# Four unused padding tiles taken out of SBUF in a two-block transformer kernel

## The chip, the cores and the metric

The kernel runs on one core of a Trainium2 chip. Its time is the device time of one execution in microseconds (us), and lower is better. A profile is one execution recorded by the hardware profiler. TensorE is PE in it (PEld for its weight loads), VectorE is DVE, ScalarE is ACT, GpSimd is POOL and SyncE is SP.

## The reference

256 tokens of width 1024 go through two different transformer blocks, two layers each, all in float32:

```python
def first_block(...):                      # two layers
    x = layer_norm(x, emb_ln_g, emb_ln_b)
    for l in range(DEPTH):
        h = hybrid_mixer(x, w_in[l], ...)              # 3 mixers, gates, 3 branch products, w_mix_out
        x = layer_norm(alpha * x + h, ...)
        h = memory_cross_attention(x, mem, xa_q[l], xa_kv[l], xa_o[l])
        x = layer_norm(alpha * x + h, ...)
        h = conv_ffn(x, ffn_w_in[l], ...)              # 1024 -> 2 x 2816 -> 1024
        x = layer_norm(alpha * x + h, ...)
def second_block(...):                     # two layers
    for l in range(DEPTH):
        x = x + 0.5 * swiglu(rms_norm_2(x, ffn1_norm[l]), ...)   # 1024 -> 2 x 2816 -> 1024
        h = rms_norm_2(x, mix_norm[l]) @ w_in[l]
        ...                                            # pooling, two attentions, a 31-tap convolution
        x = x + mix @ w_out[l]
        x = x + 0.5 * swiglu(rms_norm_2(x, ffn2_norm[l]), ...)
    return rms_norm_2(x, final_norm)
```

## The kernel before

Every weight matrix is cut into chunks of 128 partitions x 2048 elements (1 MB). There are 336 of them, and two more loads bring the memory tokens. A chunk is loaded by SP into a ring of three buffers, `raw`; ACT rounds it into `whi` (line 750), and DVE writes the rest of the value, `raw - whi`, into `wlo` (line 1350; POOL does so for eleven chunks, line 724). Activations are kept in the same two parts: the residual stream is `x`, its parts are `xh` and `xl`. The parts of the feed-forward's inner activations are `fh` and `fl`; those of the second block's mixers are `zh` and `zl`; `yh`/`yl`, `mh`/`ml`, `oh`/`ol` and `memh`/`meml` are those of the first block's branches, merged branches, cross attention and memory.

All weight products go through the helper `mm` (line 1022). Each product of a 128 x 128 piece of a weight with 256 columns is three matmuls, in the order high x high, high weight x low activation, low weight x high activation. A chunk so takes 48 matmuls of 256 columns. In `product`, kinds F, B and O have the weight stationary (loaded into the array) and the activation moving; kind T, which few chunks have, turns this round. In a row of the profile the moving operand is named first: `accM<-xh,whi` streams `xh` over `whi`, `accM<-whi,xh` streams `whi` over `xh`. The small matmuls of norms and attention have plain float32 operands and the same helper.

A feed-forward has 11 pairs of chunks that take `xh`/`xl` (written to `scoreP`, or to `turnP` and `outP` in odd pairs) and 11 that take `fh`/`fl` (written to `accM`): 33 chunks, 1584 matmuls. There are six feed-forwards, one in each layer of the first block and two in each layer of the second.

The order of the work is written out in `plan()`; engines are synchronised by semaphores only. No scheduler and no pool of buffers is involved.

SBUF tiles are taken by the helper `sb` in the order in which the code names them. A tile's place in a partition follows from the sizes of the tiles ahead of it, each begun at a multiple of 32 bytes; `ExitStack`s that are closed give their space to tiles named after them. `raw`, `whi` and `wlo` have 24,576 bytes of a partition each, `x`, `xh` and `xl` 8,192 each: all multiples of 512. So it makes sense to speak of a tile's place modulo 512 bytes, counted from the place of `whi` (the places of `raw`, `wlo` and `x` are then 0 too). Four tiles are named and never read or written: `_lead` (48 elements, 192 bytes) ahead of `xh`, `_trail` (80 elements, 320 bytes) behind `xl`, `_lead_f` (120 elements, 480 bytes) ahead of `fh`, and `_lead_z` (96 elements, 384 bytes) ahead of `zh`. Slices of these tiles that a matmul takes begin at multiples of 512 or 1024 bytes within the tile, so that a tile's place modulo 512 is that of all its operands.

Of the kernel before, what the change touches and what calls it, by code (L numbers as in the profile page):

```python
# [22 lines left out]
P = 128  # L23
# [231 lines left out]
def kernel_program(nc, xT, memT, consts, consts2, pos, par1, par2, bias, W, out):  # L255
# [3 lines left out]
    with ctx:  # L259
        def sb(name, shape, dt=F32, where=ctx):  # L260
            return where.enter_context(nc.sbuf_tensor(name, shape, dt))
# [6 lines left out]
        whi = sb("whi", [P, RING, CH], F32R)  # L268
        wlo = sb("wlo", [P, RING, CH], F32R)
        x = sb("x", [P, KT, S])  # L270
        _lead = sb("lead", [P, 48])
        xh = sb("xh", [P, KT, S], F32R)
        xl = sb("xl", [P, KT, S], F32R)
        _trail = sb("trail", [P, 80])
        c0 = sb("c0", [P, NC0])
        ones = sb("ones", [P, P])
        par = sb("par", [P, NP1])
# [66 lines left out]
        ff = ExitStack()  # L344
# [2 lines left out]
        fa = sb("fa", [P, 512], where=ff)  # L347
        fth = sb("fth", [P, 512], where=ff)
        fp = sb("fp", [P, 512], where=ff)
        _lead_f = sb("lead_f", [P, 120], where=ff)  # L350
        fh = sb("fh", [P, 2, 2, S], F32R, ff)
        fl = sb("fl", [P, 2, 2, S], F32R, ff)

# [11 lines left out]
        sgm = sb("sgm", [P, 512], where=ff)  # L365
        yc = sb("yc", [P, 2, S], where=ff)
        yc2 = sb("yc2", [P, 2, S], where=ff)
        _lead_z = sb("lead_z", [P, 96], where=ff)
        zh = sb("zh", [P, KT, S], F32R, ff)
        zl = sb("zl", [P, KT, S], F32R, ff)  # L370
        ff.close()
# [1560 lines left out]
```

How the kernel before makes its waits and increments, by code:

```python
    def claim(self, pe, signal, key):  # L93
        if self.reader is not None:
            pe.wait_ge(self.reader[0].sem, self.reader[0].at(self.reader[1]))
        self.reader = (signal, key)
# [341 lines left out]
        def await_split(engine, c):  # L438
            signal = pool_lo if c in by_pool else split_lo
            engine.wait_ge(signal.sem, signal.at(c))
# [12 lines left out]
        def await_chunk(engine, c):  # L453
            signal, key = finished(c)
            engine.wait_ge(signal.sem, signal.at(key))
# [1 line left out]
        def await_x(engine, n, b):  # L457
            if n in ended:
                engine.wait_ge(resid.sem, resid.at((n, b)))
            elif n == 0:
                engine.wait_ge(x_in[b], 16)
            else:
                engine.wait_ge(xnew.sem, xnew.at((END1, b)))
# [166 lines left out]
        @block.sync  # L631
# [5 lines left out]
            for c in chunks:  # L637
                r = c["c"] % RING
                if c["c"] >= RING:
                    await_split(sp, c["c"] - RING)
                src = memT if c["kind"] == "M" else W[c["p"]]
                sp.dma_start(raw[:, r, :], src).then_inc(landed[r], 16)
                for n in wins:
                    if c["c"] == by_role["dq", hs[n]["l"]][0]["c"] + 12 + hs[n]["j"]:
                        if nbias >= 3:
                            sp.wait_ge(biased.sem, biased.at(wins[nbias - 3]))
                        sp.dma_start(biasr[:, nbias % 3, :, :], bias[nbias]).then_inc(bias_in[nbias % 3], 16)
                        nbias += 1
            for b in range(NB):
```

## Time and profile before

| | us |
|---|---|
| median of 3 runs | 2300.04 |
| lowest, highest | 2292.75, 2300.78 |
| time of the profiled execution | 2300.04 |
| its span, first to last instruction | 2298.2 |
| TensorE busy (share of the span) | 2162.8 (94%) |
| VectorE busy | 1441.8 (63%) |
| ScalarE busy | 1044.7 (45%) |
| GpSimd busy | 164.5 (7%) |
| mean granted TensorE clock | 0.968 |

The profiled execution's time is 1.8 us more than its span, and it is the median itself. Busy shares of different engines overlap in time. A matmul's start is measured and its end modelled, so how fast matmuls follow each other is read from the length of a stretch and the number of matmuls in it, not from the mean duration of one, which is longer than the distance between two starts.

### The profile page before, as it was taken

Reading aid. Unit: us, or ns where it says so; the run is one execution under the profiler, and the core shown is the slowest. Engines: PE = TensorE matmul, PEld = TensorE weight load, DVE = VectorE, ACT = ScalarE, POOL = GpSimd, SP = SyncE. Lnnn points to the kernel's source line nnn. Section 1 sums busy time; section 2 is a strip of 40 time slices with the busy share of each in tenths; the row PEclk is TensorE's granted clock in tenths of the full one; section 3 lists DMA queues with packets and bytes.
Section 4 is the critical chain, followed back from the end, with each engine's and each line's share of the span. In section 5 each row is a group of like instructions: output and inputs, shape, how many; then the busy total and the mean of one; then the engine's idle time right before and its main releaser. Section 6 shows DMA issues by size and latency. Waiting matters only on the chain.

```text
span 2298.2 us, 39542 instructions
## 1 busy us (share of the span) xinstructions
PE 2162.8 (94%) x17460; PEld 2104.8 (92%) x17460; DVE 1441.8 (63%) x1616; ACT 1044.7 (45%) x1250; POOL 164.5 (7%) x109
## 2 busy tenths in 40 slices
PE   7999999899899999989998999779999999779998
PEld 7999999899889999989998999669999999769997
DVE  5665554676666556457776656947566566945655
ACT  5554454444445445445444434534444444633443
POOL 0000010100100001010000000501000000500000
PEclk8999999999999999999998999989999999989999
DMA  5444543345434454445553554314554554213542
GB/s 195 162 151 180 202 158 140 130 183 184 150 136 177 160 189 150 165 156 193 193 184 113 187 191 152 113 55 168 201 187 163 202 183 165 105 61 112 204 181 91
DMA packets 52857, 366.07 MB, mean 159 GB/s; under 512 B 5904, under 2 KB 5904, under 8 KB 9296
## 3 DMA queue, kind: packets, MB, share of 16 engines
q1 hardware_dynamic: 52272, 361.21, 43.6%
q8 instruction: 138, 2.26, 0.4%
q0 software_dynamic: 416, 2.35, 0.3%
q14 instruction: 31, 0.25, 0.0%
HBM read 362.49 MB, written 1.05 MB: 158 GB/s over the span
## 4 chain that ended last, share of the span: by engine, by line
PE 77%; DVE 10%; issue 10%; ACT 3%; POOL 0%; DMA 0%; POOLq 0%; ACTq 0%; DVEq 0%
PE accM L1022 44%; PE scoreP L1022 16%; PE outP L1022 8%; PE turnP L1022 7%; DVE wlo L1350 2%; PE turnP L1209 1%; DVE xl L1368 1%; DVE yc L1726 1%; ACT whi L750 1%; ACT ew L931 1%; PE outP L1236 0%; DVE acc L1383 0%; DVE cen L1428 0%; DVE cen L1434 0%; DVE mrs L1668 0%
## 5 line engine op out<-in xcount | busy, mean ns | idle before, releaser
L1350 DVE TENSOR_TENSOR wlo<-raw,whi 128x2048 fp32r<-128x2048 f32 x325 | 749.6, 2307 | 412.2 <-ACT whi L750 410.9
L750 ACT ACTIVATE whi<-raw 128x2048 fp32r<-128x2048 f32 x336 | 640.1, 1909 | 243.8 <-PE accM L1022 155.6
L1022 PE MATMUL accM<-xh,whi 128*128 128x256 f32 x1152 | 339.7, 295 | 16.1 <-DVE xl L1448 10.4
L1022 PE MATMUL scoreP<-xh,whi 128*128 128x256 f32 x1152 | 326.9, 284 | 17.6 <-DVE xl L1448 9.2
L1022 PE MATMUL accM<-xl,whi 128*128 128x256 f32 x1152 | 326.5, 283 | 0.0
L1022 PE MATMUL accM<-xh,wlo 128*128 128x256 f32 x1152 | 326.1, 283 | 0.0
L1022 PE MATMUL scoreP<-xl,whi 128*128 128x256 f32 x1152 | 324.8, 282 | 0.0
L1022 PE MATMUL scoreP<-xh,wlo 128*128 128x256 f32 x1152 | 324.6, 282 | 0.0
L1022 PE MATMUL accM<-fh,whi 128*128 128x256 f32 x1056 | 295.0, 279 | 0.0
L1022 PE MATMUL accM<-fl,whi 128*128 128x256 f32 x1056 | 295.0, 279 | 0.0
L1022 PE MATMUL accM<-fh,wlo 128*128 128x256 f32 x1056 | 295.0, 279 | 0.0
L1022 PEld LDWEIGHTS accM<-xh,whi 128*128 128x128 f32 x1152 | 222.0, 193 | 26.5 <-issue 26.0
L1022 PEld LDWEIGHTS scoreP<-xh,whi 128*128 128x128 f32 x1152 | 221.2, 192 | 19.2 <-issue 18.5
L1022 PEld LDWEIGHTS accM<-xl,whi 128*128 128x128 f32 x1152 | 222.1, 193 | 2.1 <-issue 1.9
L1022 PEld LDWEIGHTS accM<-xh,wlo 128*128 128x128 f32 x1152 | 223.6, 194 | 0.0
L1022 PEld LDWEIGHTS scoreP<-xl,whi 128*128 128x128 f32 x1152 | 220.9, 192 | 0.2
L1022 PEld LDWEIGHTS scoreP<-xh,wlo 128*128 128x128 f32 x1152 | 219.5, 191 | 0.0
L1022 PEld LDWEIGHTS accM<-fh,whi 128*128 128x128 f32 x1056 | 199.7, 189 | 0.0
L1022 PEld LDWEIGHTS accM<-fl,whi 128*128 128x128 f32 x1056 | 199.7, 189 | 0.0
L1022 PEld LDWEIGHTS accM<-fh,wlo 128*128 128x128 f32 x1056 | 198.2, 188 | 0.0
L724 POOL TENSOR_TENSOR wlo<-raw,whi 128x2048 fp32r<-128x2048 f32 x11 | 50.7, 4606 | 1366.0 <-ACT whi L750 1366.0
L1022 PE MATMUL turnP<-xh,whi 128*128 128x256 f32 x480 | 134.1, 279 | 0.0
(269 smaller groups left out, 4505.1 us busy)
## 6 DMA issues: line engine op xcount, KB each, us to landing
raw<-in_W SPq DMA_DIRECT2D x336, 1024.0 KB, 4.8
biasr<-in_bias SPq DMA_DIRECT2D x16, 256.0 KB, 2.6
raw<-in_memT SPq DMA_DIRECT2D x2, 1024.0 KB, 4.8
cc<-in_consts POOLq DMA_DIRECT2D x1, 1536.0 KB, 7.0
x<-in_xT SPq DMA_DIRECT2D x4, 256.0 KB, 4.7
out<-x SPq DMA_DIRECT2D x4, 256.0 KB, 2.5
c<-in_consts SPq DMA_DIRECT2D x1, 464.5 KB, 6.6
par<-in_par POOLq DMA_DIRECT2D x2, 203.5 KB, 3.8
```

The costliest lines, as they stand in the source:

```text
L724: nc.gpsimd.tensor_tensor(wlo[:, slot(chunks[n]), :], raw[:, n % RING, :], whi[:, slot(chunks[n]), :].bitcast(F32), ALU.subtract)\
L750: nc.scalar.activation(whi[:, slot(c), :], raw[:, n % RING, :], ACT.Copy).then_inc(split_hi.sem, 1)
L931: ins = nc.scalar.activation(ew[:, e0 + i, :], src, ACT.Exp, bias=negmax[:, e0 + i:e0 + i + 1], scale=scale, accum_out=rsum[:, s0 + i:s0 + ...
L1022: return nc.tensor.matmul(dst, a, b, start=start, stop=stop, skip_group_check=True)
L1209: ins = nc.tensor.transpose(turnP[:, k * S + t * P:k * S + (t + 1) * P], src[t][:, k * P:(k + 1) * P], ident)
L1350: v.tensor_tensor(wlo[:, slot(c), :], raw[:, n % RING, :], whi[:, slot(c), :].bitcast(F32), ALU.subtract).then_inc(split_lo.sem, 1)
L1368: ins = v.scalar_tensor_tensor(xl[:, k, :], x[:, k, :], gain(n, k), xh[:, k, :].bitcast(F32), ALU.mult, ALU.subtract)
L1726: ins = v.scalar_tensor_tensor(yc[:, m, :], src, w, yc[:, m, :], ALU.mult, ALU.add)
```

## The change

The four unused tiles are no longer allocated. Nothing else is changed: every engine has the same instructions with the same operands and waits, in the same order as before. Only addresses move.

```diff
         x = sb("x", [P, KT, S])
-        _lead = sb("lead", [P, 48])
         xh = sb("xh", [P, KT, S], F32R)
         xl = sb("xl", [P, KT, S], F32R)
-        _trail = sb("trail", [P, 80])
         c0 = sb("c0", [P, NC0])
...
         fp = sb("fp", [P, 512], where=ff)
-        _lead_f = sb("lead_f", [P, 120], where=ff)
         fh = sb("fh", [P, 2, 2, S], F32R, ff)
         fl = sb("fl", [P, 2, 2, S], F32R, ff)
...
         yc2 = sb("yc2", [P, 2, S], where=ff)
-        _lead_z = sb("lead_z", [P, 96], where=ff)
         zh = sb("zh", [P, KT, S], F32R, ff)
         zl = sb("zl", [P, KT, S], F32R, ff)
```

Places modulo 512 bytes, counted from `whi`:

| tiles | before | after |
|---|---|---|
| `raw`, `whi`, `wlo`, `x`, `c0` | 0 | 0 |
| `xh`, `xl` | 192 | 0 |
| `fh`, `fl` | 192 | 224 |
| `zh`, `zl` | 320 | 480 |
| `yh`, `yl`, `mh`, `ml`, `oh`, `ol`, `memh`, `meml`, `eT`, `kx`, `qx`, `vx`, `va`, `vb`, `ew`, `wd` | 192 | 192 |
| `ones` | 160 | 160 |

## Rows read from the trace of the kernel before

**Rows 1.** The page: busy time of an engine, shares of the chain that ended last.

```profile
span 2298.2 us, 39542 instructions
PE 2162.8 (94%) x17460; PEld 2104.8 (92%) x17460; DVE 1441.8 (63%) x1616; ACT 1044.7 (45%) x1250; POOL 164.5 (7%) x109
PE 77%; DVE 10%; issue 10%; ACT 3%; POOL 0%; DMA 0%; POOLq 0%; ACTq 0%; DVEq 0%
```

**Rows 2.** Windows inside the six feed-forwards: start:end, length, busy time (instructions).

```profile
core 0: us, PE busy (x) PEld busy (x) DVE busy (x) ACT busy (x) POOL busy (x), PEclk, DMA share, GB/s
425.00:600.00 175.00, 175.00 (x1488) 175.00 (x1487) 121.13 (x133) 82.78 (x75) 0.00 (x0) 1.00 0.51 187
1024.00:1190.00 166.00, 166.00 (x1467) 166.00 (x1466) 119.22 (x128) 80.49 (x73) 0.00 (x0) 1.00 0.55 197
1240.00:1400.00 160.00, 160.00 (x1361) 160.00 (x1360) 105.05 (x100) 67.81 (x52) 0.00 (x0) 1.00 0.53 191
1580.00:1740.00 160.00, 160.00 (x1414) 160.00 (x1414) 103.87 (x85) 68.54 (x52) 0.00 (x0) 1.00 0.57 199
1760.00:1925.00 165.00, 165.00 (x1402) 165.00 (x1403) 101.45 (x82) 69.25 (x51) 0.00 (x0) 1.00 0.52 190
2110.00:2260.00 150.00, 150.00 (x1275) 150.00 (x1275) 94.82 (x76) 63.91 (x47) 0.00 (x0) 1.00 0.53 190
```

**Rows 3.** The chain in order of time, pieces in feed-forwards: start, length, matmuls.

```profile
447.69 11.31 PE scoreP L1022 x96
459.00 5.65 PE accM L1022 x48
...
1045.96 10.88 PE scoreP L1022 x96
1056.84 5.44 PE accM L1022 x48
```

**Rows 4.** Weight loads of the first feed-forward, 425:600: busy, mean ns.

```profile
L1022 PEld LDWEIGHTS scoreP<-xh,whi 128*128 128x128 f32 x175 | 33.6, 192 | 0.0
L1022 PEld LDWEIGHTS scoreP<-xl,whi 128*128 128x128 f32 x176 | 33.0, 188 | 0.0
```

**Rows 5.** The same of the second feed-forward, 1024:1190.

```profile
L1022 PEld LDWEIGHTS scoreP<-xh,whi 128*128 128x128 f32 x176 | 33.0, 188 | 0.0
```

**Rows 6.** The same of the third, 1240:1400.

```profile
L1022 PEld LDWEIGHTS scoreP<-xl,whi 128*128 128x128 f32 x160 | 30.7, 192 | 0.0
L1022 PEld LDWEIGHTS scoreP<-xh,whi 128*128 128x128 f32 x160 | 30.0, 188 | 0.0
```

**Rows 7.** The same of the first block's branches, 200:260.

```profile
L1022 PEld LDWEIGHTS accM<-yh,wlo 128*128 128x128 f32 x75 | 14.4, 192 | 0.0
L1022 PEld LDWEIGHTS accM<-yh,whi 128*128 128x128 f32 x74 | 13.9, 188 | 0.0
```

**Rows 8.** Small float32 weight loads by tile: duration ns min/median/max, first and last start.

```profile
L1022 PEld LDWEIGHTS accM<-vx,eT x32: 187/190/190, 347.7 to 963.1; 128*128 128x128 f32 x32
L1022 PEld LDWEIGHTS turnP<-x,ones x112: 186/190/337, 4.9 to 1201.3; 128*128 128x128 f32 x112
```

**Rows 9.** Their matmuls, in the same form.

```profile
L1022 PE MATMUL accM<-vx,eT x32: 378/379/379, 347.8 to 963.3; 128*128 128x256 f32 x32
L1022 PE MATMUL turnP<-x,ones x112: 377/379/765, 4.9 to 1201.5; 128*128 128x256 f32 x112
```

**Rows 10.** Groups of DVE and ACT: busy us, mean ns, idle time before and its releaser.

```profile
L1350 DVE TENSOR_TENSOR wlo<-raw,whi 128x2048 fp32r<-128x2048 f32 x325 | 749.6, 2307 | 412.2 <-ACT whi L750 410.9
L1346 DVE TENSOR_TENSOR meml<-raw,memh 128x2048 fp32r<-128x2048 f32 x2 | 4.6, 2284 | 0.0
L1593 DVE SCALAR_TENSOR_TENSOR fl<-fp,fh 128x512 fp32r<-128x512 f32 x66 | 45.4, 687 | 17.5 <-ACT fh L906 17.5
L1448 DVE TENSOR_TENSOR xl<-x,xh 128x512 fp32r<-128x512 f32 x6 | 4.1, 684 | 0.0
L750 ACT ACTIVATE whi<-raw 128x2048 fp32r<-128x2048 f32 x336 | 640.1, 1909 | 243.8 <-PE accM L1022 155.6
```

## The prediction

> **What bounds the kernel now.** I read the page's engine line and chain first, then the windows of the six feed-forwards, then the chain in order of time, then weight loads by tile. TensorE is busy for 2162.8 of 2298.2 us, and 77% of the chain that ended last is its matmuls [rows 1]. In the windows inside the feed-forwards TensorE is busy for the whole length at full granted clock, with VectorE and ScalarE at 60 to 75% and 40 to 50% [rows 2]. So there the only thing that sets the time is how fast one matmul follows another.
>
> That pace has two values. The length of each window over its number of matmuls gives 117.6, 113.2, 117.6, 113.2, 117.7 and 117.6 ns (a matmul or two that lie across an edge are counted too many) [rows 2]. The chain gives it without that error: 96 matmuls in 11.31 us are 117.8 ns each in the first feed-forward, 96 in 10.88 us are 113.3 ns in the second. Within one feed-forward the matmuls that stream `xh` and `xl` and those that stream `fh` and `fl` have the same pace: 48 of the latter take 5.65 us in the first (117.7 ns) and 5.44 us in the second (113.3 ns) [rows 3]. Call them the slow and the quick pace. Four feed-forwards ran at the slow one, the first, third, fifth and sixth; two at the quick one. Each keeps its pace through its 33 chunks, and the windows cover most of each.
>
> The difference is worth 1584 x (11.31 - 10.88) / 96 = 7.1 us for a feed-forward. The three runs before lie at 2292.75, 2300.04 and 2300.78 us; the lowest is 7.3 us below the median. That is the size of one feed-forward at the other pace, though no trace of that run shows it.
>
> **What the change does, part by part.** It removes no instruction and no wait and adds none. It moves addresses, and the cost of that can only be in how long an access takes.
>
> *Tiles that move by 512 bytes* (`c0` to `otok`, and those of the first block behind them) keep their place modulo 512 against the weights, and I cost them at nothing; whoever holds that a larger period matters has no row here for or against it.
>
> *`xh` and `xl` move from 192 to 0*, the place of the weights. They are the operands of most products, and in the feed-forwards the load of the next weight piece runs while `xh` or `xl` streams. If TensorE's two reads disturbed each other when they begin at the same place, it would show here. The trace has pairs of operands at the same place: `eT` is stationary and `vx` moving, both at 192. Such a load takes 190 ns in the median and such a matmul 379 ns. With `ones` at 160 stationary and `x` at 0 moving they take 190 and 379 ns as well [rows 8, 9]. So at difference 0 and at difference 160 both are equal to the nanosecond. Two doubts remain. These matmuls are plain float32, and they stream more slowly than the three-part products: 379 ns against the 276 to 281 of the others, so a small delay could hide. And the loads are compared, but not in the tight alternation of the feed-forwards.
>
> A second reading speaks against addresses as the cause of the slow pace. In the first feed-forward the loads for `xh,whi` take 192 ns and all others 188 [rows 4]; in the third it is the load for `xl,whi` that takes 192, and `xh,whi` has 188 [rows 6]; in the branches, also at the slow pace, it is the load for `yh,wlo` [rows 7]. At the quick pace all have 188 [rows 5]. The tiles and their places are the same in the first, second and third feed-forward. So one load in three is long in the slow pace, but any of the three can be the long one, and the same addresses run without it. It looks like a rhythm in which loads and matmuls lock when a stage starts, and not like two particular addresses that clash. What it costs: at least 0, if the places do not matter. At most, by the nearest rows, what the slow pace costs against the quick one wherever the kernel now has the quick one (the slower rival below). I take 0, the value of the rows at difference 0.
>
> The Trainium skill ("SBUF — State Buffer", section "Who interferes with whom") gives TensorE two SBUF read ports of its own, one for the moving operand and one for the weight load, and states that "PE and ACT never wait on anyone". By it the places are free, and the sum stays at 0; by the rival below it would be +24 us. The equal loads of rows 8 agree with the rule; the two paces of rows 3 show that something in that alternation still costs 4.5 ns a matmul that the ports as described do not explain.
>
> *`fh` and `fl` move from 192 to 224, `zh` and `zl` from 320 to 480.* Both now start at an odd multiple of 32 bytes. `ones` does so already and its load and matmul are the unremarkable ones above [rows 8, 9]. I take 0; bounds as for `xh`, but for a third of the feed-forwards' matmuls at most, 528 in each of six, at 4.5 ns 14 us in all for `fh`, less where they already run at the slow pace.
>
> *VectorE and ScalarE.* VectorE reads `raw` and `whi` at difference 0 for 2307 ns, and `raw` and `memh` at difference 192 for 2284 ns: 1% [rows 10]. If all of this were the place, the writing of `xl` (684 ns for 512 elements, `x` with `xh`, now at difference 0) would grow by 7 ns. A norm has four such steps at most and there are fewer than twenty norms, so under 0.6 us, and POOL does part of them beside other work. `fl<-fp,fh` takes 687 ns with `fp` at 224 and `fh` at 192, the same as 684 for the other pair of places [rows 10]; it ends at difference 0. Nothing in ScalarE's rows can be compared by place; it idles 243.8 us ahead of its largest group [rows 10], and this idle time hides a few ns an instruction. I take 0 for all of it. If that cover were gone, one nanosecond on each of the 336 `whi` activations would be 0.3 us.
>
> *Sum.* 2300.0 (the profiled execution: span 2298.2 and 1.8 around it, which is also the median) + 0 = 2300 us. Its own uncertainty is the pace at which each stage happens to start: one feed-forward more or less gives 2293 to 2307.
>
> **The rivals.**
>
> *Slower: the same place holds TensorE at the slow pace.* The load of the next weight piece begins within a few ns of the matmul that streams `xh` (both are busy throughout, rows 2). With both at place 0 the first reads would meet each time, and the quick pace could not be reached or held. Then the second and fourth feed-forwards, now quick, cost 2 x 7.1 = 14.2 us more. Outside the feed-forwards there are 336 x 48 - 6 x 1584 = 6624 weight matmuls, worth 6624 x 4.48 ns = 29.7 us between all quick and all slow; if a third of them are quick now, as of the feed-forwards, that is 9.9 us. Together 24.1: 2324 us. It decides as soon as both quick feed-forwards are lost, since 14.2 is already more than 0.5%. For it: something costs 4.5 ns a matmul in most of this kernel, and most of its matmuls use `xh` and `xl`. Against it: the slow pace exists with the places apart, and the loads at difference 0 are not longer. A pace slower still than 117.8 ns is possible under it, but no row has one.
>
> *Faster: the new places let the rhythm fall out quick.* If the paces depend on small timing at the start of a stage, moved addresses may change it. Two of the four slow feed-forwards going quick, with their share of the rest (29.7 / 6 x 2 = 9.9), give 2300 - 14.2 - 9.9 = 2276; two alone 2286. All quick would be 2300 - 4 x 7.1 - 19.8 = 2252 us. For it: two feed-forwards show the quick pace with the same tiles. Against it: nothing in the rows links a place to the quick pace.
>
> *The change does nothing because no places differ.* `xh` begins at the end of `x` and its place follows from sizes in the code, so this can't be; but `mh`, `oh`, `yh` and `memh` keep their place, and only products of `xh`, `fh` and `zh` can react.
>
> **How the numbers follow.** No change, with one feed-forward's play either way: 0.44. Slow pace fixed or worse: 0.35, nearly as much, because the rows at difference 0 are of slower matmuls than those that count. Faster by two feed-forwards or more: 0.17. The remaining 0.04 is shared by redraws in which the stages merely fall otherwise, half each way. About 0.5%, 11.5 us, is what a measurement of this kernel can tell from no change. That gives faster 0.19, same 0.44, slower 0.37. The likeliest case is 2300 us, its own range 2293 to 2307. The range that holds 8 in 10 has to take in the slower case at 2324 with some play above it, one feed-forward's 7 us, and of the faster ones the edge: 2283 to 2331 us.
>
> **What would show it.** If places do not matter: windows inside the six feed-forwards again at 113.3 or 117.8 ns, in whatever order, with both paces present; loads of 188 and 192 ns; VectorE's 2307 and 684 ns unchanged. The slower rival: all six feed-forwards at 117.8 ns or more, the branches and `mh` products, which do not use `xh`, still at either pace. The faster one: more than two feed-forwards at 113.3. I would be wrong in kind if a pace appeared that neither of these is, above all if within one feed-forward the matmuls on `xh` and those on `fh` had different paces, which they never have now; or if the time came from VectorE or ScalarE.

## The result, and the profile after

The changed kernel takes 2331.6 us (median of 4 runs, 2329.7 to 2339.9), the kernel before, run beside it, 2296.4 (4 runs, 2282.8 to 2300.8). The ratio is 1.0176, with a 95% interval of 1.0154 to 1.0199: slower by 35 us, where no change was forecast. It is the ratio of means and takes in 30 executions of the changed kernel (2326.9 to 2339.9, mean 2334.6), so it is not that of the two medians; a 31st, in a slower state of the chip at a mean granted clock of 0.829, took 2457.1 us and is left out.

Below is the page of the changed kernel, the lines that answer to [rows 1] and, of DVE, to [rows 10].

```profile
span 2331.4 us, 39542 instructions
PE 2199.6 (94%) x17460; PEld 2140.3 (92%) x17460; DVE 1442.1 (62%) x1616; ACT 1042.6 (45%) x1250; POOL 163.8 (7%) x109
L1346 DVE TENSOR_TENSOR wlo<-raw,whi 128x2048 fp32r<-128x2048 f32 x325 | 748.5, 2303 | 428.6 <-ACT whi L746 428.4
```

The span grew by 33.1 us and TensorE's busy time by 36.8. VectorE's is the same to 0.3 us, ScalarE's is 2.1 us less. So the time is in TensorE. Windows inside the six feed-forwards of the changed kernel (columns as in [rows 2]):

```profile
430.00:605.00 175.00, 175.00 (x1468) 175.00 (x1467) 119.81 (x129) 81.61 (x75) 0.00 (x0) 1.00 0.51 183
1035.00:1200.00 165.00, 165.00 (x1384) 165.00 (x1383) 111.21 (x119) 76.81 (x70) 0.00 (x0) 1.00 0.53 190
1260.00:1420.00 160.00, 160.00 (x1343) 160.00 (x1342) 102.94 (x100) 67.53 (x51) 0.00 (x0) 1.00 0.52 191
1608.00:1770.00 162.00, 162.00 (x1360) 162.00 (x1359) 99.53 (x81) 64.84 (x49) 0.00 (x0) 1.00 0.53 189
1795.00:1960.00 165.00, 164.90 (x1382) 164.73 (x1382) 100.49 (x83) 67.30 (x51) 0.24 (x1) 1.00 0.52 188
2140.00:2290.00 150.00, 150.00 (x1259) 150.00 (x1258) 92.13 (x74) 62.82 (x47) 0.00 (x0) 1.00 0.52 184
```

Length over matmuls is 119.1 to 119.4 ns in all six, at full granted clock. Before, it was 117.6 in four of them and 113.2 in two [rows 2]. The chain in order of time splits this by operand (start us, length us, what; `scoreP`, `turnP` and `outP` take `xh` and `xl`, `accM` takes `fh` and `fl`), for the first feed-forward and the second:

```profile
441.48 5.76 PE outP L1018 x48
447.24 5.68 PE accM L1018 x48
452.92 11.51 PE scoreP L1018 x96
...
1057.49 11.51 PE scoreP L1018 x96
1068.99 5.68 PE accM L1018 x48
```

96 matmuls in 11.51 us are 119.9 ns, 48 in 5.76 are 120.0; 48 of `fh` and `fl` in 5.68 are 118.3. Before, both sorts had one pace, 117.8 or 113.3 [rows 3]. Two paces now stand side by side within one feed-forward, in all six, and neither occurred before. The weight loads of the first feed-forward answer to [rows 4]:

```profile
L1018 PEld LDWEIGHTS scoreP<-xh,wlo 128*128 128x128 f32 x176 | 33.7, 192 | 0.0
L1018 PEld LDWEIGHTS scoreP<-xl,whi 128*128 128x128 f32 x175 | 33.6, 192 | 0.0
L1018 PEld LDWEIGHTS scoreP<-xh,whi 128*128 128x128 f32 x175 | 33.5, 192 | 0.0
L1018 PEld LDWEIGHTS accM<-fh,whi 128*128 128x128 f32 x154 | 29.0, 188 | 0.0
```

The 192 ns that one load in three had now stand at all three. A quick feed-forward becomes (1056 x 6.6 + 528 x 5.0) ns = 9.6 us longer, a slow one (1056 x 2.1 + 528 x 0.5) = 2.5 us: 2 x 9.6 + 4 x 2.5 = 29.2 us of the span's 33.1. Outside them the products slow down likewise. The order of the matmuls is the same in both traces, so their starts can be compared one by one: those that are followed within 130 ns in both take 41.3 us longer in all (`xh` and `xl` 34.4, `fh` and `fl` 6.5, all others together 0.4, since the branches' `yh` and `yl` went the other way, from 117.8 to 113.5). All other distances together are 7.3 us shorter. The largest part of that is in the mixers of the second block's second layer, shown here by windows over the same 974 matmuls, in the kernel before and then in the changed one:

```profile
1925.80:2102.50 176.70, 144.19 (x974) 130.66 (x973) 115.74 (x156) 81.67 (x142) 42.89 (x24) 0.87 0.27 96
```

```profile
1964.00:2133.30 169.30, 136.99 (x974) 125.11 (x974) 114.96 (x156) 81.27 (x142) 42.90 (x24) 0.92 0.28 100
```

They take 7.4 us less in the changed kernel, at a mean granted clock of 0.92 instead of 0.87. In the first layer's mixers it went the other way (1446.8 to 1561.2 at 0.87, 1468.8 to 1588.5 at 0.83: 5.3 us more). TensorE pauses often in these stages, and they run partly at the lower clock. Nothing shows that the change moves that one way or the other, and it makes a single pair of traces uncertain by some us.

The other engines have no part in it. In the changed kernel the distance behind a matmul on `xh` or `xl` is 119.9 ns on average both where VectorE, ScalarE and GpSimd are all idle (866 matmuls) and where at least one is busy (8626).

### The profile page after: what moved, and what is told of

Same layout as the page of the kernel before. It is cut to its first block, busy times and chain, and to the rows that moved or that the text cites. A ratio compares the mean times of both kernels' runs of the same rounds, so it can differ in the third digit from the quotient of the medians.

```text
span 2331.4 us, 39542 instructions
## 1 busy us (share of the span) xinstructions
PE 2199.6 (94%) x17460; PEld 2140.3 (92%) x17460; DVE 1442.1 (62%) x1616; ACT 1042.6 (45%) x1250; POOL 163.8 (7%) x109
## 4 chain that ended last, share of the span: by engine, by line
PE 78%; issue 9%; DVE 9%; ACT 3%; POOL 0%; DMA 0%; POOLq 0%; ACTq 0%; DVEq 0%
PE accM L1018 44%; PE scoreP L1018 17%; PE outP L1018 9%; PE turnP L1018 8%; DVE wlo L1346 1%; PE turnP L1205 1%; DVE xl L1364 1%; DVE yc L1722 1%; ACT ew L927 1%; ACT whi L746 1%; PE outP L1232 0%; ACT xh L759 0%; DVE cen L1424 0%; DVE cen L1430 0%; DVE rraw L1639 0%
## 5 line engine op out<-in xcount | busy, mean ns | idle before, releaser
L1346 DVE TENSOR_TENSOR wlo<-raw,whi 128x2048 fp32r<-128x2048 f32 x325 | 748.5, 2303 | 428.6 <-ACT whi L746 428.4
L1018 PEld LDWEIGHTS scoreP<-xh,wlo 128*128 128x128 f32 x1152 | 224.4, 195 | 0.0
L1018 PE MATMUL outP<-xh,whi 128*128 128x256 f32 x480 | 135.8, 283 | 0.0
```

The source lines that it names most:

```text
L1018: return nc.tensor.matmul(dst, a, b, start=start, stop=stop, skip_group_check=True)
L1346: v.tensor_tensor(wlo[:, slot(c), :], raw[:, n % RING, :], whi[:, slot(c), :].bitcast(F32), ALU.subtract).then_inc(split_lo.sem, 1)
```

## The experiments

Each kernel below is the changed kernel with other places. They were timed in five groups, each on another chip and with the kernel before beside it, so ratios compare better than times of different groups do. Where no range is given, a kernel was executed once. A place counts from `whi`, as in the table ahead of the prediction. Where a place off the 32-byte grid was wanted, the two halves of a pair were cut out of one tile behind a few unused elements:

```diff
-        xh = sb("xh", [P, KT, S], F32R)
-        xl = sb("xl", [P, KT, S], F32R)
+        xp = sb("xp", [P, 4 + 2 * KT * S], F32R)
+        xh, xl = (xp[:, 4 + i * KT * S:4 + (i + 1) * KT * S].rearrange("p (k s) -> p k s", k=KT)
+                  for i in range(2))
```

This is called "x by 16 inside" below (4 elements are 16 bytes), and likewise for f (`fq`), for w (`whi` and `wlo` in `wp`) and for the others. Paces are means over all matmuls of an operand that start less than 130 ns behind the one before; where two values are given, they are those that blocks of twelve matmuls keep to. The first question was which of the three moves costs the time.

### Only the padding around x put back

```diff
         x = sb("x", [P, KT, S])
+        _lead = sb("lead", [P, 48])
         xh = sb("xh", [P, KT, S], F32R)
         xl = sb("xl", [P, KT, S], F32R)
+        _trail = sb("trail", [P, 80])
```

> Only the two tiles around xh and xl are put back: xh and xl at place 192 (modulo 512 bytes, counted from whi), fh/fl at 224 and zh/zl at 480 as in the changed kernel. Theory D (each matmul's pace follows from the difference of place between the operand that streams and the weight piece that is loaded meanwhile): matmuls on xh and xl leave 120.0 ns and run at 113.3 or 117.8 ns, those on fh stay near 118.3 ns. If the products on fh throw the rhythm out of the quick pace each time, xh runs at 117.8 and the kernel takes about 2316 us; if not, 2290 to 2310 us. Theory S (what counts is only how the rhythm starts in a stage, addresses act through that): paces as in before, 113.3 or 117.8 for both xh and fh. Theory R (one relation alone, that of xh, matters): as before, 2296 us, with fh at 113.3 or 117.8.

Measured: 2288.0 us (10 runs, 2282.4 to 2294.0), 0.9986 of the kernel before (0.9961 to 1.0010). The whole loss is gone. The chain of its first feed-forward:

```profile
438.18 5.44 PE outP L1020 x48
443.62 5.67 PE accM L1020 x48
449.29 10.91 PE scoreP L1020 x96
460.21 5.67 PE accM L1020 x48
465.88 5.47 PE turnP L1020 x48
```

`fh` and `fl` at 224 keep their 118.1 ns, as in the changed kernel. But `xh` and `xl` at 192 are at 113.3 in this feed-forward, which ran at 117.8 before, and nearly everywhere else (mean 114.6, before 116.2). Against the profiled execution of before, with its four slow feed-forwards, that is 6.1 us more on `fh` and `fl` and 14.7 less on `xh` and `xl`, by the starts of the same matmuls in both traces; the span, 2280.9, is 17.3 us less, so some 9 of them lie elsewhere (the mean granted clock is 0.972 here, 0.968 there).

### Only the padding of f and z put back

```diff
+        _lead_f = sb("lead_f", [P, 120], where=ff)
         fh = sb("fh", [P, 2, 2, S], F32R, ff)
...
+        _lead_z = sb("lead_z", [P, 96], where=ff)
         zh = sb("zh", [P, KT, S], F32R, ff)
```

> Only the tiles ahead of fh and zh are put back: fh/fl at 192 and zh/zl at 320 as before, xh and xl at 0 as in the changed kernel. Theory D: matmuls on xh stay at 120.0 ns, those on fh leave 118.3 for 113.3 or 117.8; with 113.3, as the branches behind xh in the changed kernel, 3168 x 5.0 ns = 16 us less than the changed kernel, about 2316 us; with 117.8, 2330 us. Theory R: as the changed kernel, 2332 us. Theory S: no fixed 120.0 ns.

Measured: 2323.1 us (2321.0 to 2325.7), 1.0153 (1.0108 to 1.0197). Nearly all of the loss stands, and it is that of `xh` and `xl` at place 0:

```profile
447.81 5.46 PE accM L1020 x48
453.26 11.50 PE scoreP L1020 x96
464.77 5.46 PE accM L1020 x48
```

119.8 ns on `xh` and `xl`, and `fh` and `fl` at 192 now at the quick pace between them (113.7 ns). So f at 192 is quick where x beside it is slow: the two do not share one pace, as they seemed to in [rows 3]. The 16 us that the expectation gave f against the changed kernel are 14.8 by the starts; the time came out at 2323 and not 2316, as 4.9 us more than there went by where the matmuls do not follow each other closely.

### x at 64, and everything moved by 64

```diff
+        _lead = sb("lead", [P, 16])
         xh = sb("xh", [P, KT, S], F32R)
```

> 64 bytes ahead of xh and nothing else: xh/xl at 64, yh, mh, oh and memh at 256, fh/fl at 288, zh/zl at 32. If the paces repeat every 128 bytes: xh as at 192 (113.3 or 117.8 ns), yh, mh, oh and memh as at 0 (120.0), fh and zh (32 modulo 128) unknown. If they repeat every 256 bytes: xh at 64 as zh was at 320 (117.7), yh as at 0 (120.0). If every 512 bytes: none of these need be seen before. If all that matters is being at the very same place: xh, yh, fh and zh all off 120.0.

Measured: 2310.4 us. Behind `xh` everything moves as well: y, m, o and mem to 256, f to 288, z to 32.

```profile
442.46 5.65 PE outP L1019 x48
448.11 5.60 PE accM L1019 x48
453.71 11.31 PE scoreP L1019 x96
465.02 5.76 PE accM L1019 x48
470.78 5.44 PE turnP L1019 x48
476.22 5.44 PE outP L1019 x48
```

At 64, x has again the two paces, 113.3 and 117.8. One sees it change over: 11.31 us for 96 matmuls ahead of an `f` chunk, 5.44 for 48 behind it. The chunk between them takes 5.76 us, and the later ones 5.61 (116.7 ns and a transition). And `yh`, `mh`, `oh` and `memh` at 256 run at 120.0 (`x` at 0 in the changed kernel has the same), where they had 113.3 or 117.8 at 192.

The second kernel has one 64-byte tile ahead of `raw`, so that weights and activations move together:

```diff
+        _pad_a = sb("pad_a", [P, 16])
         raw = sb("raw", [P, RING, CH])
```

> 64 bytes ahead of raw: every tile of the changed kernel moves by 64 bytes, all differences of place are as in the changed kernel (xh 0, fh 224, zh 480, yh 192). Theory D: paces as in the changed kernel, xh 120.0 ns, fh 118.3, branches 113.3 or 117.8, about 2332 us. Theory A (what counts is where an operand begins in SBUF, not the difference): xh begins where e3 has it and has the pace it has there; the time differs from the changed kernel's wherever e3's does.

Measured: 2329.7 us, x at 120.0, f at 118.3, z at 118.2, y at 113.3, each as in the changed kernel. So it is the place relative to another tile that counts, not where anything begins by itself. That this tile is the weights' and not `raw`, which has the same place in all kernels with the weights on the grid, needs a kernel that takes the two apart (the one with weights, x and f all off the grid, below).

### The halves of x at two places

```diff
+        _lead = sb("lead", [P, 16])
         xh = sb("xh", [P, KT, S], F32R)
+        _lead_l = sb("lead_l", [P, 16])
         xl = sb("xl", [P, KT, S], F32R)
...
+        _lead_f = sb("lead_f", [P, 24], where=ff)
```

with f by 16 inside as well. In these two and in the next two kernels I took places modulo 128 where modulo 256 is right (shown further down): what the expectations call 0 for `xl` is 128, and what they call 80, 48, 16 and 112 for f is 208, 176, 144 and 112.

> xh at 64 and xl at 0 (places modulo 128 bytes from whi), fh/fl at 80, yh and mh at 64, zh at 96. While xh streams, a whi piece is loaded; while xl streams, a wlo piece. Theory D per pair (each matmul waits by the difference of place of its own pair): the pace on x is a mixture, the matmul on xl 120 ns and those on xh 113.3 or 117.8, mean 115.5 to 118.5. Theory L (one lasting rhythm, set by the worst pair): 120.0 for all three. fh at 80: between its values at 64 (113.3 or 117.8) and 96 (118.3) if places below 32 bytes matter; 118.3 or 113.3/117.8 exactly if only a coarser grain does. About 2310 us by the first, 2325 by the second.

Measured: 2331.0 us; `xh` at 64, `xl` at 128. f (208) has 119.0 ns.

```profile
1266.32 11.32 PE scoreP L1022 x96
1277.64 5.72 PE accM L1022 x48
1283.35 5.66 PE turnP L1022 x48
```

x has a mean of 117.9 here, as in the slow pace, but made up otherwise, by the starts in nanoseconds: a matmul on `xl` is followed after 115.3 ns, one on `xh` over `whi` after 118.3, one on `xh` over `wlo` after 120.0, and so on in every triple. So the cost differs from one matmul to the next, and `xh` at 64 has neither of the two paces that it has there when `xl` is at 64 too.

```diff
+        _lead_l = sb("lead_l", [P, 16])
         xl = sb("xl", [P, KT, S], F32R)
+        _trail = sb("trail", [P, 16])
...
+        _lead_f = sb("lead_f", [P, 16], where=ff)
```

with f by 16 inside:

> The other way round: xh at 0 and xl at 64, fh/fl at 48, yh and mh at 64, zh at 64. Theory D per pair: two of three matmuls on x at 120, the one on xl at 113.3 or 117.8, mean 117.8 to 119.3, about 2322 us. Theory L: 120.0, 2328 us. fh at 48: between 116.7 (at 32) and 113.3 or 117.8 (at 64), or one of them exactly.

Measured: 2332.0 us; `xh` at 0, `xl` at 64, x in blocks of 117.8 and 120.0 (mean 118.4), f (176) 119.1. Both times lie above what was expected (at most 2325 and 2328 us): f is slower at 208 and 176 than was taken.

### Other places: 48, 80, 112, 144

```diff
+        _lead = sb("lead", [P, 16])
...
+        _trail = sb("trail", [P, 8])
...
+        _lead_f = sb("lead_f", [P, 8], where=ff)
```

with x and f by 16 inside:

> xh/xl at 80, fh/fl at 16, zh at 32, yh at 64 (modulo 128). If the grain is finer than 32 bytes: x between its values at 64 and 96, f between 120.0 (at 0) and 116.7 (at 32). If the grain is 32 bytes: x as at 64 (113.3 or 117.8), f as at 0 (120.0). z at 32: 116.7 as fh had at 32.

Measured: 2331.3 us; x at 80 has 119.7 (120.0 and 118.3), f at 144 115.1 (116.7 and 113.3).

```diff
+        _lead = sb("lead", [P, 8])
...
+        _trail = sb("trail", [P, 16])
```

with x and f by 16 inside:

> xh/xl at 48, fh/fl at 112, zh at 0, yh at 64 (modulo 128). If the grain is finer than 32 bytes: x between 116.7 (at 32) and its values at 64, f between 118.3 (at 96) and 120.0 (at 0). If it is 32 bytes: x as at 32 (116.7), f as at 96 (118.3). z at 0: 120.0.

Measured: 2303.5 us; x at 48 has 118.3, f at 112 mostly 113.3 (mean 114.2). In the chain, `accM` now has nearly the quick pace (5.48 to 5.50 us for 48) while x beside it has 5.68 (118.3 ns):

```profile
440.42 5.68 PE outP L1022 x48
446.10 5.50 PE accM L1022 x48
451.60 11.36 PE scoreP L1022 x96
462.96 5.48 PE accM L1022 x48
```

The quick pace seemed to hold by itself at 112.

### The weights off the grid

```diff
-        whi = sb("whi", [P, RING, CH], F32R)
-        wlo = sb("wlo", [P, RING, CH], F32R)
+        wp = sb("wp", [P, 4 + 2 * RING * CH], F32R)
...
+        _lead = sb("lead", [P, 24])
...
+        _trail = sb("trail", [P, 16])
...
+        _lead_f = sb("lead_f", [P, 24], where=ff)
```

This was meant as the cheap way to bring all activations to 112: w by 16 inside, rather than everything else. It puts x, y, m, o and mem at 112 modulo 256, but f and z at 240.

> Every pair of activation (x, f, z, y, m, o, mem) and weight at 112 modulo 128 bytes, where fh mostly ran at 113.3 ns in e8. If 112 is a place with the quick pace alone: all weight matmuls at 113.3 to 114.2 ns, 16128 x (116.3 - 113.3 to 114.2) = 34 to 48 us less than the kernel before: 2250 to 2262 us. If e8's 113.3 came from what ran just ahead of fh (x at 48) and not from the place: paces of 116 to 120 and 2295 to 2345 us.

Measured: 2338.8 us (2335.7 to 2343.7), 1.0193 (1.0154 to 1.0232). The 2250 to 2262 of the expectation missed by over 75 us.

```profile
472.62 5.76 PE turnP L1022 x48
478.38 5.76 PE outP L1022 x48
484.14 5.68 PE accM L1022 x48
```

x and y, both at 112, run at 119.6 and 120.0 ns, not at 113.3. Two more with the weights off the grid went along. The first has w by 16 inside and no `_lead` (x at 16, f at 144 modulo 256):

```diff
+        wp = sb("wp", [P, 4 + 2 * RING * CH], F32R)
...
+        _trail = sb("trail", [P, 16])
...
+        _lead_f = sb("lead_f", [P, 24], where=ff)
```

> Every such pair at 16 modulo 128, where fh had 113.3 and 116.7 ns in about equal parts in e7. If the place alone decides: mean near 115.1, 16128 x (116.3 - 115.1) = 19 us less than before, 2277 us. If it depends on what comes ahead: anything from all 113.3 (2252 us) to all 116.7 (2307 us).

Measured: 2329.4 us (2321.1 to 2332.9), 1.0140 (1.0102 to 1.0178). The 2252 to 2307 of the expectation missed too. x at 16 has 118.4, f at 144 has 119.9, where f at 144 had 115.1 with the weights on the grid. The second has w by 8 inside (x at 120, f at 248):

```diff
+        wp = sb("wp", [P, 2 + 2 * RING * CH], F32R)
...
+        _lead = sb("lead", [P, 24])
...
+        _trail = sb("trail", [P, 16])
...
+        _lead_f = sb("lead_f", [P, 24], where=ff)
```

> Every such pair at 120 modulo 128, 8 bytes from the place of the weights. If the grain is 16 bytes: the pace of one of its neighbours exactly, 0 (120.0 ns) or 112 (e9's). If it is finer: a third value between. If small shifts as such matter and not the place: as e9.

Measured: 2311.8 us; x 118.0, f 115.8.

The fourth of this group has the weights on the grid, x at 0, y, m, o and mem at 256, and f and z at 128 modulo 256:

```diff
+        _trail = sb("trail", [P, 16])
...
+        _lead_f = sb("lead_f", [P, 24], where=ff)
```

> Every such pair at 0 modulo 128. Theory D: 120.0 ns for all weight matmuls. Against the changed kernel (x at 0, 119.8 on average; f and z 118.3; y, m, mem, o 113.5 to 117.8) that is 3110 x 1.7 + 1650 x 4.4 + 300 x 1.8 ns = 13 us more: about 2345 us, with no 113.3 and no 117.8 in it. A theory in which only x matters: 2332 us.

Measured: 2348.9 us, the slowest. Its chain in the first feed-forward, and a window in which only y products run:

```profile
444.92 5.76 PE outP L1020 x48
450.68 5.70 PE accM L1020 x48
456.38 11.52 PE scoreP L1020 x96
```

```profile
204.00:216.00 12.00, 12.00 (x102) 12.00 (x102) 8.02 (x5) 4.46 (x3) 0.00 (x0) 1.00 0.57 210
```

x, y, m, o and mem are all at 120.0, f and z at 128 modulo 256 at 118.7. The place at 256 is as bad as that at 0, the one at 128 is another. What follows from the group: with the weights on the grid the difference of places sets the pace; with the weights 8 or 16 bytes off it, the same difference gives another one.

### The quick place with the weights on the grid

```diff
+        _lead = sb("lead", [P, 24])
...
+        _lead_z = sb("lead_z", [P, 16], where=ff)
```

with x and f by 16 inside: both at 112 modulo 256, z at 192, y, m, o and mem at 64.

> As before in the places of weights, but xh/xl and fh/fl both at 112 (the latter 368, modulo 512), 16 bytes off an even place; the weights stay where they are, unlike in e9. Theory D (the difference alone): x as in e9 at 112, 119.6 ns on average, about 2335 us. Theory B (the difference, and how the weight pieces themselves lie on a 32- or 64-byte grain): x as fh in e8, 114.2 ns, since there too the weights lie evenly: 9470 x (116.2 - 114.2) + 3110 x (116.3 - 114.2) ns = 25 us less than before, 2270 us.

Measured: 2272.7 us (4 runs, 2271.3 to 2274.5), against 2293.8 of the kernel before beside it (17 runs, 2284.3 to 2309.6): 0.9898 (0.9852 to 0.9944). It is faster than both kernels. A line of its page (TensorE is busy for 27 us less than in [rows 1]), and its chain in the first feed-forward:

```profile
PE 2135.7 (94%) x17460; PEld 2076.6 (91%) x17460; DVE 1439.6 (63%) x1616; ACT 1045.7 (46%) x1250; POOL 164.4 (7%) x109
```

```profile
436.33 5.44 PE outP L1022 x48
441.77 5.44 PE accM L1022 x48
447.21 10.88 PE scoreP L1022 x96
458.09 5.44 PE accM L1022 x48
```

All six feed-forwards run at 113.3 ns throughout, and the four runs lie within 3.2 us of each other.

```diff
+        _lead = sb("lead", [P, 48])
...
+        _trail = sb("trail", [P, 16])
...
+        _lead_f = sb("lead_f", [P, 32], where=ff)
...
+        _lead_z = sb("lead_z", [P, 16], where=ff)
```

with f by 16 inside:

> xh/xl at 192 as before, fh/fl at 112, zh/zl, branches and the rest at 192. In e1 the products on fh at another place (224) brought xh back to 113.3 ns after each, and fh itself ran at 118.2. If that holds at 112 and fh has the 114.2 of e8: the feed-forwards at 113.3 to 114.3 ns, 4 x 7 us less than the profiled kernel before, about 2272 us, and 12 us less than e1. If fh at 112 does not bring xh back: as the kernel before, 2280 to 2300 us.

Measured: 2284.6 us (12 runs, 2276.5 to 2290.8), 0.9955 (0.9932 to 0.9978). With x at 192, where before had it, and only f at 112, x has 113.3 and now and then 117.8 (mean 114.5). The expectation's 2272 missed by 12 us.

```diff
+        _lead = sb("lead", [P, 32])
...
+        _lead_f = sb("lead_f", [P, 40], where=ff)
```

> xh/xl at 128, fh/fl at 0, zh at 0, branches at 64. In e12 fh at 384 (128 modulo 256) had 118.7 ns and everything at 0 or 256 had 120.0. If the places repeat every 256 bytes: x 118.7, f 120.0. If they repeat every 128 and fh is different for its own order of weight pieces: x 120.0, f 118.7.

Measured: 2331.6 us. This tells a period of 128 bytes from one of 256:

```profile
475.63 5.69 PE outP L1020 x48
481.32 5.74 PE accM L1020 x48
487.06 11.39 PE scoreP L1020 x96
```

x at 128 has 118.6 ns, f at 0 has 119.7. In the kernel with all at 0 or 128, x at 0 had 120.0 and f at 128 had 118.7: the paces go with the places and change operands with them. With a period of 128 all four would be equal.

```diff
-        whi = sb("whi", [P, RING, CH], F32R)
-        wlo = sb("wlo", [P, RING, CH], F32R)
+        wp = sb("wp", [P, 4 + 2 * RING * CH], F32R)
...
+        _lead = sb("lead", [P, 40])
```

with w, x and f by 16 inside:

> The weights and the activations x and f all moved by 16 bytes off the even grain, with their difference 192 as in the kernel before. Theory D: 113.3 or 117.8 ns as before, 2280 to 2300 us. Theory B: another pace for both x and f, since the weight pieces no longer begin on the grain.

Measured: 2277.1 us. Weights, x and f are all moved by 16 bytes off the grid, and x and f have their old difference, 192. Here x and f ran at 113.3 in all six feed-forwards, while y, m, o and mem, on the grid and so at 144 against the weights, have 120.0, as f at 144 in the kernel above that has its weights off the grid as well. Only one execution was profiled, so whether 192 keeps the quick pace in this form stays open. This kernel is also the one that takes the weights and `raw` apart: x and f are at 192 from the weights and at 208 from `raw`. Their 113.3 ns is a pace of 192; f at 208 from both had 119.0. So it goes with the weights, as far as one kernel off the grid can tell.

### All operands at 112

This is the kernel with x and f at 112 (`_lead` of 24), and `yh`/`yl`, `mh`/`ml`, `memh`/`meml`, `oh`/`ol` and `zh`/`zl` cut out of one tile each, in this way, with the tiles that keep them apart made longer by as much:

```diff
+        _trail = sb("trail", [P, 8])
...
-        yh = sb("yh", [P, 3, 4, S], F32R, part1)
-        yl = sb("yl", [P, 3, 4, S], F32R, part1)
+        yp = sb("yp", [P, 64 + 2 * 12 * S], F32R, part1)
+        yh, yl = (yp[:, 4 + i * 12 * S:4 + (i + 1) * 12 * S].rearrange("p (a b s) -> p a b s", a=3, b=4)
+                  for i in range(2))
...
+        _lead_f = sb("lead_f", [P, 56], where=ff)
...
+        _lead_z = sb("lead_z", [P, 56], where=ff)
```

> Weights where they are; xh/xl, fh/fl, yh/yl, mh/ml, oh/ol, memh/meml and zh/zl all at place 112 modulo 256. In the kernel with x and f alone at 112 (2272.7 us) those two families ran at 113.3 and 113.4 ns, y, m and o at 117.8, mem at 116.6, z at 115.9. Theory (the difference of the places of streamed operand and weights sets the pace, and 112 gives 113.3 whatever the tile): all families at 113.3 to 114; 572 + 382 + 374 matmuls of y, m and o save 4.5 ns each (6.0 us), 374 of mem 3.3 (1.2 us), 294 of z 2.6 (0.8 us): 2272.7 - 8.0 = 2265 us. Rival A (those products wait for other things in the branches, so their pace does not reach the end): y, m, o at 113.3 but 2270 to 2273 us. Rival B (112 is quick only for the tiles of the feed-forwards, by the rhythm of their stages): y, m, o stay at 117.8 or slower, 2272 us or more.

Measured: 2269.3 us (10 runs, 2265.1 to 2272.4), 0.9930 (0.9902 to 0.9958). Windows in which only y products run, in the kernel with x and f at 112 and in this one:

```profile
200.00:212.00 12.00, 12.00 (x104) 12.00 (x104) 7.28 (x5) 4.95 (x3) 0.00 (x0) 1.00 0.59 216
```

```profile
200.00:212.00 12.00, 12.00 (x109) 12.00 (x108) 9.06 (x6) 4.06 (x3) 0.00 (x0) 1.00 0.58 218
```

y goes from 117.8 to 113.3 ns, m from 117.8 to 113.6, o from 117.8 to 114.5, mem from 116.6 to 114.1: four more families become quick at 112, or nearly so, whatever the tile, and rival B falls. z, with few matmuls, does not: about half of it runs at 113 to 114 ns, the rest at 116 to 119. Rival A falls too: the matmuls up to the first feed-forward are through 2.9 us sooner, and those between it and the second 1.5. The time fell by less than the 8 us expected: the span from 2272.7 to 2269.0. The paces account for most of that. y, m, o and mem save 2.6 + 1.6 + 1.2 + 0.9 = 6.3 us; z hardly changed (115.9 to 115.6), and the 368 matmuls of kind T on `memh` and `meml`, where the weight moves and the activation is stationary, went from 115.8 to 120.0 and cost 1.5 back, which makes 4.8 against the span's 3.7. The two kernels were timed in different groups; their ratios to the kernel before overlap, so the small gain over the first is read from the traces and not shown by the times.

## Why the prediction was wrong, point by point

**What bounds the kernel.** Right: TensorE's pace set the differences. The distances of matmuls that follow each other closely in both traces, against the kernel before, give 2298.2 + 52 = 2350 us for the kernel with all at 0 or 128 (its span is 2347.1), and 2298.2 - 28 = 2270 for that with x and f at 112 (2272.7).

**`xh` and `xl` from 192 to 0: "I take 0".** This is the step that failed, and it made most of the error: this move alone gives a ratio of 1.0153 where the full change gives 1.0176, and the full change without it 0.9986. `xh` and `xl` went from a mean of 116.2 ns to 119.9, 34.4 us by their starts, where the sum has 0. What misled were the rows of the small float32 matmuls [rows 8, 9]. They have the same load time at difference 0 and at 160, but they follow each other every 216 ns by their starts, where the products have 113 to 120. These 216 ns stay the same to 1 ns in the changed kernel and in that with all at 0 or 128, for `vx` over `eT` as for `x` over `ones`: matmuls at this distance do not feel the place at all, and say nothing on those at half of it. The prediction wrote this doubt down and still took the value of these rows. The long loads of [rows 4, 6, 7] were read as speaking against addresses, since the same addresses ran without them. At 192, though, both rhythms are possible; that one place allows two paces does not say that another place allows them as well.

**The slower rival.** What it said of the paces came true, and its size was too small; its reason, that the first reads meet, no run shows. It held x at 117.8, the slowest pace that any row of before has, and said itself that a slower one could not be excluded. x went to 120.0, in the branches and norm stages too. Its 24.1 us should have been 41.3, of which other stretches gave 7.3 back: per quick feed-forward 9.6 instead of 7.1, 2.5 for each slow one instead of 0, and some 12 outside the feed-forwards instead of 9.9. It was right on the branches: y at 113.3 and m at 117.8 ns are the old two paces, since their places did not move.

**`fh`, `fl` to 224 and `zh`, `zl` to 480: "I take 0".** Wrong as well. f is fixed at 118.3 at 224, where 192 had a mean of 116.3 in the kernel before, which is 6.5 us by the starts, within the 14 us of the bound. What it is worth depends on x. Beside x at 0, f at 192 has 113.7, so the move costs 14.8 us by the starts, beyond the bound (8.5 by the medians 2323.1 and 2331.6, of different groups). Beside x at 192, with a chunk of f at 224 between two of x, x is nearly always at the quick pace, and the kernel is as fast as before. There the zero holds for the time, but by two effects that cancel.

**The faster rival.** The kernel with only the padding around x put back did what it describes, nearly all of x at the quick pace, with 0.9986 as its price and not the 0.99 of 2276 us, since f is slow for it. In the changed kernel it could not occur, since no trace has x at 0 at the quick pace.

**VectorE and ScalarE.** Right: 2303 ns against 2307 for `wlo`, busy sums equal to 0.3 and 2.1 us.

**The Trainium skill.** "SBUF — State Buffer", section "Who interferes with whom", was cited with "PE and ACT never wait on anyone" and with two read ports of PE's own, independent of each other. By it, all of these kernels should have the same pace. They have 113.3 to 120.0 ns at full granted clock, with the same instructions. The measurement decides: how the places of the moving and the stationary operand lie to each other does set the pace. "TensorE: Matmul & The Clock Gate", section "Back-to-back issue gap", gives N / 2.4 + 2.5 ns as the gap of an isolated matmul at the higher clock, an estimate of 109.2 ns for 256 columns. For a stream of pairs of a weight load and a matmul, which these kernels have, it says that both set the spacing, and gives 81 ns at 128 columns and 131 at 512. The 113.3 to 120.0 ns here, at 256 columns, lie between these two, and above the 109.2; what makes up the 4 ns between 109.2 and the lowest pace found, no run shows.

**The range and the chances.** The upper end, 2331, was the rival's 2324 with one feed-forward's play; the result is 2331.6, beyond it. The sentence that a pace slower than 117.8 is possible should have been given a price in the range, and was not. That the range missed by so little is luck: of the 41.3 us by which the close matmuls grew, 7.3 came back in stretches that the change does not explain.

## What to carry to other kernels

Where TensorE alternates weight loads and short matmuls without a pause, the place of the streamed operand against the weights is worth about 6% of a matmul's pace (113.3 to 120.0 ns here), and some 3% of this kernel between the best placement and the worst (2269 and 2349 us; against the kernel before beside each, 0.993 and, by a single execution, 1.022). The chain in order of time shows it, as length over count for each operand. Padding tiles that nothing reads may be carrying such an offset, so put the offset in the code as a number, and measure it for the operands that most products stream.

A pace is read only from a stretch with the same kind of instruction at the same density; rows of slower instructions say nothing on a cost that their slack can hide. Where an offset allows two paces, as 64 and 192 do here, runs of one kernel may differ by several us for that alone. This is likely but not shown, as one execution of each kernel was profiled. The kernels with x and f, or all, at 112 spread least.

## What the runs showed of the hardware

Mean pace of the float32r matmuls of 256 columns with a weight load each, at full granted clock, by the difference of places (streamed operand less weights, modulo 256, the weights on a 32-byte grid):

| difference | ns | read from |
|---|---|---|
| 0 | 120.0 | x (changed kernel), y, m, o, mem, f |
| 32 | 116.7 | f |
| 48 | 118.3 | x |
| 64 | 113.3 or 117.8 | x |
| 80 | 120.0, some 118.3 | x |
| 112 | 113.3 | x, f, y, m |
| 128 | 118.7 | x, f, z |
| 144 | 113.3 and 116.7 | f |
| 176 | 119.1 | f |
| 192 | 113.3 or 117.8 | x, f (before), y, m, o |
| 208 | 119.0 | f |
| 224 | 118.3 | f, z |

- It repeats with 256 bytes, not with 128 (0 and 256 both have 120.0, 128 has 118.7). Moving everything by 64 bytes leaves it as it is.
- It is the same whether the other engines are idle or busy meanwhile (119.9 ns on x in the changed kernel).
- At 64 and 192 either pace can lock in. It then lasts, in the kernel before through whole feed-forwards; with x at 64, it was seen to change over as a chunk at another place passed between.
- The weights' own place on the grid matters besides: 8 or 16 bytes off it, the table does not hold (112 gives 120.0, 144 gives 120.0).
- It is seen in the loads in part: 188 ns at the quick pace, 192 at 120.0 ns a matmul; but f at 224, with 118.3 ns a matmul, has loads of 188 as well.
- Kind T, with the weights streamed over `xh` at 112, runs at 119.7 ns and so doesn't profit from that place.
- The kernel before, with two paces at its place, spread over 25 us in two groups (17 runs, and the 11 of 13 that its ratio uses); the changed kernel, with x held at 120.0, over 13 in 30, where the shorter times go with a higher mean granted clock (0.973 at 2326.9 us, 0.967 at 2339.9); the one with x and f at 112 over 3 us in 4 runs, the one with all at 112 over 7 in 10.

What inside the chip does this, such as whether and where the two reads meet, no run here shows, and the part that the DMA transfers may have, which run throughout, was not tested by itself. That the quick pace of the kernel before came by chance at a stage's start fits its traces, but what decides it at a start was not found.
